# Decode stages of 16 rows placed inside the loop over prompt blocks

## The diff under test

The decode work is cut into five stages, s1 to s5, with buffers of its own where it needs them (`xT_s`, `a2_s`, `acv_s`, `sg_s`, `mixT_s`). Blocks 1 to 5 each emit one stage, after `fe_b(b + 1, 1)` and ahead of the next block's projection; in s4 that projection is emitted inside the decode LayerNorm. In the order of work the v tile and the heads (s2) now stand before the convolution state (s3). The two `th` buffers become one, and `onesb` shrinks to 128 columns. The bodies of the stages are the old tail's code with the new buffers; that tail is gone. Functions shared by both take their buffers from `cx`.

```diff
-        onesb = sb("onesb", [128, NB], BF16)
+        onesb = sb("onesb", [128, 128], BF16)
...
-        th = [sb("th%d" % i, [128, NB]) for i in range(2)]
-        rth = [Res("th%d" % i) for i in range(2)]
+        th0 = sb("th0", [128, NB])
+        th = [th0, th0]
+        rth0 = Res("th0")
+        rth = [rth0, rth0]
...
+        xT_s = sb("xT_s", [128, 8, NS], BF16)
+        a2_s = sb("a2_s", [128, 8, 30 + NS], BF16)
+        acv_s = sb("acv_s", [128, 8, NS], BF16)
+        sg_s = sb("sg_s", [128, 8, NS], BF16)
+        mixT_s = sb("mixT_s", [128, 16, NS], BF16)
+        cx_prompt = dict(xT=xT, rxT=rxT, a2=a2, ra2=ra2, acv=acv, racv=racv, sg2=sg2, rsg2=rsg2, mixT=mixT, rmix=rmix)
+        rsg_s = [Res("sgs%d" % c) for c in range(4)]
+        cx_sample = dict(xT=xT_s, rxT=Res("xT_s"), a2=a2_s, ra2=[Res("a2s%d" % c) for c in range(8)],
+                         acv=acv_s, racv=[Res("acvs%d" % c) for c in range(8)],
+                         sg2=[sg_s, sg_s], rsg2=[rsg_s, rsg_s], mixT=mixT_s, rmix=[Res("mixs%d" % c) for c in range(16)])
+        cx = dict(cx_prompt)
...
-            elif bi == NBLK and tile == 0:
-                load_x(0, nrows=NS, src=xs_d)
-                front_end_a(P=NS)
...
+        def sample_ctx(fn):
+            cx.update(cx_sample)
+            fn()
+            cx.update(cx_prompt)
+
+        def stage_s1():
+            rshift = Res("o")
+            S.op("sp", lambda e: e.dma_start(out=css3[:, 0:29, :], in_=st3[:, 1:30, :]), writes=[rshift],
+                 dma="o_shift")
+            out_res.append(rshift)
+            load_x(0, nrows=NS, src=xs_d)
+            front_end_a(P=NS)
+            front_end_b(0, P=NS, ntok=NS)
+            a_proj_chunks(range(8), n)
+            a_gate_chunks(n, 0)
+            a_in_rows_out(30, n, css3[:, 29, :])
+
+        def stage_s2():
+            mixT_, rmix_ = cx["mixT"], cx["rmix"]
+            v_tile(0, P=n, raw_dst=cvs_d)
+            S.op("act", lambda e: e.activation(out=yb[0][0:n, :], in_=nrm[0:n, 0, :], func=AF.Copy),
+                 reads=[rnrm[0]], writes=[ryb[0]])
+            bk, rb = nb()
+            for c in range(8):
+                S.op("pe", lambda e, bk=bk, c=c: e.transpose(out=bk[:, c * 16:c * 16 + n],
+                                                             in_=yb[0][0:n, c * 128:(c + 1) * 128],
+                                                             identity=ident[0:n, 0:n]),
+                     reads=[ryb[0], rC["ident"]], excl=[rb])
+            S.op("act", lambda e, bk=bk: e.activation(out=tmpb[0][:, 0:8 * n], in_=bk[:, 0:8 * n], func=AF.Copy),
+                 excl=[rb], writes=[rtb])
+            for h in range(8):
+                hb = head_pe(h, n, 0)
+                head_dve(h, n, 0, hb)
+                ui = h % 2
+                S.op("dve", lambda e, h=h: e.tensor_scalar(out=tmpa[:, 0:n], in0=tmpb[0][:, h * n:(h + 1) * n],
+                                                           scalar1=coefA[:, h:h + 1], scalar2=coefB[:, h:h + 1],
+                                                           op0=ALU.mult, op1=ALU.add),
+                     reads=[rtb, rC["coefA"], rC["coefB"]], writes=[rtmpa])
+                S.op("dve", lambda e, h=h, ui=ui: e.tensor_tensor(out=mixT_[:, 8 + h, 0:n], in0=tmpa[:, 0:n],
+                                                                  in1=ug2[ui][:, 0:n], op=ALU.mult),
+                     reads=[rtmpa, rug2[ui]], writes=[rmix_[8 + h]])
+
+        def stage_s3():
+            a2_, ra2_, acv_, racv_ = cx["a2"], cx["ra2"], cx["acv"], cx["racv"]
+            dma_in(xh[0:120, :], cw30_d, rxh, "cw30")
+            bkc, rbc = nb()
+            for g in range(4):
+                S.op("sp", lambda e, g=g: e.dma_start(out=xf[0:120, :], in_=st_d[g * 120:(g + 1) * 120, :]),
+                     writes=[rxf], dma="xf")
+                S.op("dve", lambda e: e.tensor_tensor(out=nrm[0:120, 1, :], in0=xf[0:120, :], in1=xh[0:120, :],
+                                                      op=ALU.mult),
+                     reads=[rxf, rxh], writes=[rnrm[1]])
+                for c in range(8):
+                    S.op("pe", lambda e, g=g, c=c: e.matmul(
+                        out=bkc[:, c * 16 + g * 4:c * 16 + g * 4 + 4], lhsT=nrm[0:120, 1, c * 128:(c + 1) * 128],
+                        rhs=sel[0:120, :], start=True, stop=True, skip_group_check=True),
+                        reads=[rnrm[1], rC["sel"]], excl=[rbc])
+            for c in range(8):
+                ai = c % 2
+                S.op("dve", lambda e, c=c, ai=ai: e.tensor_scalar(
+                    out=acc[ai][:, 0:n], in0=bkc[:, c * 16:(c + 1) * 16], scalar1=cb[:, c:c + 1], scalar2=None,
+                    op0=ALU.add), reads=[rC["cb"]], excl=[rbc], writes=[racc[ai]])
+                S.op("dve", lambda e, c=c, ai=ai: e.scalar_tensor_tensor(
+                    out=acv_[:, c, 0:n], in0=a2_[:, c, 30:30 + n], scalar=wh[:, c * CW + 30:c * CW + 31],
+                    in1=acc[ai][:, 0:n], op0=ALU.mult, op1=ALU.add),
+                    reads=[ra2_[c], rC["wh"], racc[ai]], writes=[racv_[c]])
+
+        def stage_s5():
+            out_proj_tiles([(0, ys_d[0:n, :], n, xs_d, 0)])
+
+        sample_stages = ["s1", "s2", "s3", "s4", "s5"]
+
+        def emit_sample_stage(prompt_aproj=None):
+            if not sample_stages:
+                return False
+            st = sample_stages.pop(0)
+            used = [False]
+            if st == "s1":
+                sample_ctx(stage_s1)
+            elif st == "s2":
+                sample_ctx(stage_s2)
+            elif st == "s3":
+                sample_ctx(stage_s3)
+            elif st == "s4":
+                def mid():
+                    if prompt_aproj is not None:
+                        cx.update(cx_prompt)
+                        prompt_aproj()
+                        cx.update(cx_sample)
+                        used[0] = True
+                sample_ctx(lambda: a_layernorm(n, 1, 0, P=n, mid=mid))
+            elif st == "s5":
+                sample_ctx(stage_s5)
+            return used[0]
 
...
-            if nxt:
-                for pr in range(4):
-                    cs = (2 * pr, 2 * pr + 1)
-                    halo_shift(NB, cs)
-                    a_proj_chunks(cs, NB)
-                if b + 1 == NBLK - 1:
-                    a_in_rows_out(NB, 30, csp_d)
+
+            def next_aproj(b=b, nxt=nxt):
+                if nxt:
+                    for pr in range(4):
+                        cs = (2 * pr, 2 * pr + 1)
+                        halo_shift(NB, cs)
+                        a_proj_chunks(cs, NB)
+                    if b + 1 == NBLK - 1:
+                        a_in_rows_out(NB, 30, csp_d)
+
+            consumed = False
+            if b >= 1:
+                consumed = emit_sample_stage(next_aproj)
+            if not consumed:
+                next_aproj()
...
+        while sample_stages:
+            emit_sample_stage(None)
```

More of the change, by code:

```diff
@@ L435, in front_end_b @@
         def front_end_b(tcol, P=128, ntok=128):
+            xT = cx["xT"]
+            rxT = cx["rxT"]
             for half in range(2):
@@ L461, in a_proj_chunks @@
         def a_proj_chunks(cs, n):
+            a2 = cx["a2"]
+            ra2 = cx["ra2"]
             for c in cs:
@@ L474, in a_gate_chunks @@
         def a_gate_chunks(n, par):
-            sg, rsg = sg2[par], rsg2[par]
+            sg, rsg = cx["sg2"][par], cx["rsg2"][par]
             for c2 in range(4):
@@ L567, in a_layernorm @@
         def a_layernorm(n, ntile, par, P=128, mid=None):
-            sg, rsg = sg2[par], rsg2[par]
+            sg, rsg = cx["sg2"][par], cx["rsg2"][par]
+            acv, racv, mixT, rmix = cx["acv"], cx["racv"], cx["mixT"], cx["rmix"]
             bk, rb = nb()
@@ L700, in head_dve @@
         def head_dve(h, n, ntile, hb):
+            mixT = cx["mixT"]
+            rmix = cx["rmix"]
             bk, rb, gk, grb = hb
@@ L787, in fe_b @@
                 front_end_b(tile * 128)
-            elif bi == NBLK and tile == 0:
-                front_end_b(0, P=NS, ntok=NS)
+        n = NS
+        st3 = st_d.rearrange("(s k) c -> s k c", k=30)
+        css3 = css_d.rearrange("(s k) c -> s k c", k=30)
+        def sample_ctx(fn):
[13 more added lines that the diff above has]
+            a_in_rows_out(30, n, css3[:, 29, :])
@@ L825, in build_program @@
                             for t in range(NT)])
[L827 to L879, removed]
@@ L880, in build_program @@
-        a_layernorm(n, 1, spar, P=n)
-        out_proj_tiles([(0, ys_d[0:n, :], n, xs_d, 0)])
+        while sample_stages:
+            emit_sample_stage(None)
         S.op("sp", None, reads=out_res)
```

## What the kernel has to compute

```python
def _layer(x, conv_buf, chunk_len, norm_g, w_in, conv_w, conv_b, a_ln_g, a_ln_b,
           b_ln_g, b_ln_b, w_s, b_s, w_out):
    n, t, _ = x.shape
    h = _rmsnorm(x, norm_g)
    z = h @ w_in
    a_val, a_gl, a_gate, b_u, b_v, b_gate = jnp.split(
        z, [W_A, 2 * W_A, 3 * W_A, 3 * W_A + W_B, 3 * W_A + 2 * W_B], axis=-1)
    a_in = a_val * jax.nn.sigmoid(a_gl)
    a_seq = jnp.concatenate([conv_buf, a_in], axis=1)
    a_conv = _depthwise_conv_valid(a_seq, conv_w, conv_b)
    a_out = jax.nn.silu(_layernorm(a_conv, a_ln_g, a_ln_b)) * jax.nn.silu(a_gate)
    new_buf = a_seq[:, -(CONV_WIDTH - 1):]
    vn = _layernorm(b_v, b_ln_g, b_ln_b)
    vc = vn.reshape(n, t // chunk_len, chunk_len, B_HEADS, B_HEAD_DIM)
    gated = _spatial_gate(vc, w_s, b_s).reshape(n, t, W_B)
    b_out = b_u * gated * jax.nn.silu(b_gate)
    y = x + jnp.concatenate([a_out, b_out], axis=-1) @ w_out
    return y, new_buf, b_v[:, -chunk_len:]
```

## Baseline

| what | value |
|---|---|
| median of 3 executions | 1153.34 us (1153.18 to 1156.3) |
| the profiled execution's own time | 1157.81 us |
| its span on the slowest core | 1156.3 us |
| PE busy over the span | 787.6 us (68%) |
| PE busy in the 120 us from 660 us on | 101.78 us, clock 0.89 |
| PE busy in the 106.30 us from 1050 us on | 44.09 us, clock 0.66 |
| DVE, ACT, POOL busy over the span | 509.4, 277.5, 83.3 us |
| copy css<-st (DRAM to DRAM, in block 7) | 1856.0 KB, 13.5 us to landing |
| output projection of the decode rows, L742, from 1137.53 us | 8.93 us |

### One profiled run, no edit

One profiled execution on the slowest core, in us unless ns is written; L12 is line 12 of the kernel. 1 busy time (PEld: TensorE's weight loads), 2 busy tenths in 40 slices (PEclk: granted clock), 3 DMA queues, 4 the chain that ended last, 5 costly groups with the idle time before them and its releaser, 6 DMA issues.

```text
span 1156.3 us, 17188 instructions; the slowest of 8 cores (1145.3 to 1156.3 us)
## 1 busy us (share of the span) xinstructions
PE 787.6 (68%) x5942; PEld 560.6 (48%) x5966; DVE 509.4 (44%) x1250; ACT 277.5 (24%) x608; POOL 83.3 (7%) x190
## 2 busy tenths in 40 slices
PE   0000029989788979788888889887988878767124
PEld 0000027776476547645664667366736663653112
DVE  1222302643383329353825481547155615565124
ACT  0000032133123312331233132313231333112112
POOL 6000000000000000001000100010001000100000
PEclk9999999999898889899988998898889988987566
DMA  9999970530352034204420540054005202540320
GB/s 181 165 177 178 190 144 2 164 93 19 91 147 74 19 92 148 72 20 129 127 56 19 164 147 1 19 165 142 5 19 180 71 6 80 174 125 19 92 54 6
DMA packets 44150, 109.11 MB, mean 94 GB/s; under 512 B 4666, under 2 KB 17082, under 8 KB 44032
## 3 DMA queue, kind: packets, MB, share of 16 engines
q1 hardware_dynamic: 24768, 74.32, 22.2%
q0 software_dynamic: 19296, 33.69, 15.6%
HBM read 107.41 MB, written 19.26 MB: 110 GB/s over the span
## 4 chain that ended last, share of the span: by engine, by line
PE 39%; DMA 22%; DVE 15%; issue 10%; ACT 10%; POOL 2%; SPq 1%; DVEq 1%; ACTq 0%; POOLq 0%
PE pb L457 24%; DMA dg_scratch<-s_mixT 7%; PE pb L651 5%; DMA s_dslot<-dg_scratch 5%; PE pb L742 4%; PE pb L541 3%; ACT s_xT L446 3%; DMA s_yb<-x 3%; DVE s_mixT L369 3%; DMA y<-s_yb 3%; DVE s_mixT L627 2%; DMA s_xf<-x 2%; DVE s_tmpb L633 2%; POOL s_small L418 2%; DVE s_acc L555 2%
## 5 line engine op out<-in xcount | busy, mean ns | idle before, releaser
L457 PE MATMUL pb<-s_xT,s_W 128*128 128x256 bf16 (+1 forms) x2880 | 332.5, 277 | 47.0 <-ACT s_xT L446 26.8
L457 PEld LDWEIGHTS pb<-s_xT,s_W 128*128 128x128 bf16 x2880 | 272.4, 104 | 94.7 <-issue 50.0
L541 PE MATMUL pb<-s_a,s_dslot 128*128 128x256 bf16 x1536 | 190.0, 277 | 33.8 <-DMA s_dslot<-dg_scratch 33.7
L541 PEld LDWEIGHTS pb<-s_a,s_dslot 128*128 128x128 bf16 x1536 | 144.3, 99 | 69.3 <-issue 42.5
L742 PE MATMUL pb<-s_WO,s_mixT 128*128 128x512 bf16 (+1 forms) x528 | 145.7, 426 | 33.5 <-DVE s_mixT L627 32.5
L555 DVE SCALAR_TENSOR_TENSOR s_acc<-s_a,s_wh,s_acc 128x256 f32<-128x256 bf16 x320 | 129.5, 477 | 0.1
L742 PEld LDWEIGHTS pb<-s_WO,s_mixT 128*128 128x128 bf16 (+1 forms) x544 | 56.9, 106 | 119.1 <-issue 73.8
L440 PE MATMUL pb<-s_ident,s_xh 128*128 128x128 f32 (+1 forms) x136 | 19.3, 289 | 133.5 <-ACT s_xh L431 133.1
L418 POOL TENSOR_TENSOR s_small<-s_small,s_mhalf 128x1 f32<-128x1 f32 (+2 forms) x60 | 36.5, 608 | 952.6 <-DVE s_small L427 335.1
L440 PEld LDWEIGHTS pb<-s_ident,s_xh 128*128 128x128 f32 (+1 forms) x136 | 15.7, 150 | 136.7 <-issue 136.6
L470 DVE SCALAR_TENSOR_TENSOR s_a<-s_th,pb 128x256 bf16<-128x256 f32 (+1 forms) x72 | 28.1, 393 | 117.9 <-ACT s_th L467 116.6
(11 more groups left out here) (88 smaller groups left out, 594.9 us busy)
## 6 DMA issues: line engine op xcount, KB each, us to landing
s_dslot<-dg_scratch SPq DMA_DIRECT2D x128, 384.0 KB, 5.0
s_W<-w_in POOLq DMA_DIRECT2D x12, 1024.0 KB, 64.4
s_xf<-x SPq DMA_DIRECT2D x17, 512.0 KB, 5.0
s_yb<-x POOLq DMA_DIRECT2D x16, 512.0 KB, 4.0
y<-s_yb POOLq DMA_DIRECT2D x16, 512.0 KB, 5.3
dg_scratch<-s_mixT SPq DMA_DIRECT2D x8, 992.0 KB, 11.3
s_WO<-w_out POOLq DMA_DIRECT2D x4, 1024.0 KB, 132.9
s_xf<-st SPq DMA_DIRECT2D x4, 480.0 KB, 4.1
```

Source lines behind the costliest of these rows:

```text
L457: S.op("pe", lambda e, k=k: e.matmul(out=bk[:, col0:col0 + n], lhsT=W[:, k, fcol:fcol + 128], rhs=xT[:, k, 0:n], start=(k == 0), stop=(k = ...
L541: S.op("pe", lambda e, k=k, sl=sl, k0=k0: e.matmul(out=bk[:, 0:n], lhsT=dslot[:, sl, k - k0, :], rhs=a2[:, c, k:k + n], start=False, stop= ...
```

## A guess before measuring

The prediction took TensorE's program order to bound the middle blocks and latency the tail. About 75 us removed less 70.5 us added left some 4 us of gain: 1150 us, range 1134 to 1167 us.

## Measured

Run time went down by 1.2%.

The changed kernel takes 1143.05 us (median of 10 executions, 1139.49 to 1145.5); the kernel before, run beside it, takes 1155.51 us. The ratio is 0.9881, with a 95% interval of 0.9858 to 0.9905: some 13.8 us faster (11 to 16 us). The forecast was about 4 us.

The account below looks back on a forecast made before the run.

Parts of the forecast that it names:

- That the tail goes, about 75 us: At the end: the latency-bound decode tail goes, about 75 us; a kernel without it would end near 1088 us.
- the state copy: In block 7: the copy that held its last convolution weights back goes, a wait of up to 5.6 us.
- That TensorE's order makes the stages nearly as long in the blocks: In blocks 1 to 5: stages stand in TensorE's order ahead of the next projection, mostly waits, 70.5 us in all.
- That only the 3.39 us wait for s_xT can hide work: Ahead of the next projection: only this wait hides some stage work; s5, 8.93 us of matmuls, costs about 5.5 net.
- the load of the 16 rows: In s1: it queues behind the state copy, 13.5 us to land; with the chain behind it about 21 us.
- The strongest way to the other side: Longer s1 and s3 waits and lower-clock matmuls behind them: 82 us go in, kernel takes 1161 us; 0.34 for slower.
- The sum: Whole kernel: 75 us removed at the end less 70.5 us added in the blocks, some 4 us of gain.

## Review

### Why the prediction was right about the direction and wrong about the size

The main cause of the gain is the place of the decode work. After the last prompt block it was a chain of waits: of the 74.86 us between the last prompt store's issue and the end, TensorE was busy for 25.71 us. With the stages put back behind the loop, and the new buffers and order kept, the kernel took 1154.97 us against 1153.54 before (ratio 1.0003). With no decode work at all it took 1075.4 us. So the decode rows cost some 80 us (75 to 84) where they were and 67.7 us inside the blocks.

**That the tail goes, about 75 us: right.** From the last store's issue to the end it fell from 76.4 to 5.2 us (the forecast had allowed 6 to 7 for what remains), as the mean of eight cores, and block 7 came out 2.3 us shorter, together 73.5. The forecast gave the state copy (the old decode state copied to the output) as the reason for block 7, from one wait of 5.6 us on one core. That is not shown: the 16 rows' norm and transposes left block 7 too, and with all stages put back behind the loop, where the copy still ran beside block 7, the block was already 2.0 us shorter.

**That TensorE's order makes the stages nearly as long in the blocks: right for the stages that wait.** Blocks 1 to 4 grew by 18.7, 9.9, 21.3 and 8.0 us against the kernel without decode work, where 21, 13, 21 and 10 were forecast. The state loop of the third stage kept 23.1 us of waits, where it had 25.8 in the tail.

**That only the 3.39 us wait for s_xT can hide work, so that the output projection (s5) costs 5.5 us net: wrong; this is the step that failed.** Block 5 took 111.0 us with s5 and 111.5 us without decode work. The forecast took the 8.93 us that the output matmuls needed in the tail and took off the wait. Two things were missed. First, the 8.93 us were measured in the tail, where the clock averaged 0.61 (0.79 during these matmuls); inside the block, at 1.00, the same 32 matmuls took 7.07 us. Second, filling the wait also gives back what comes behind it: in the kernel before, the granted clock behind such a wait was 0.50, the 1.2 GHz level, for 3.3 us, and the next projection took 16.01 us in the mean; behind s5 it took 13.98 us in the mean of eight cores, at a clock of 1.00. So s5 is 7.07 less 3.39 less 2.03 us, some 1.6 us by TensorE's rows. The remaining 2 us to the measured -0.5 are not explained; the period of this block differed by 7 us between the cores of the execution without decode work.

This was tested without the decode work. In the kernel before, 16 matmuls put into that wait, with results that nothing reads, made it 17.6 us faster (ratio 0.9847, 0.9809 to 0.9885), 2.5 us for each of seven blocks. 32 of them, as much TensorE work as s5, cost only 1.1 us a block (0.6 to 1.6). The Trainium skill, in "TensorE: Matmul & The Clock Gate", section "HAM oscillation — how this bites in real kernels", describes the same pattern for waits on DMA: each wait between batches of matmuls lets the clock drop, and the next batch starts cold; this case's trace agrees for a wait on ScalarE, with 0.50 behind the wait and 1.00 behind the fill, though 3 of 48 projections ran at full speed behind the same wait.

**The other stages got little back.** On one measure, from the first to the end of the last matmul, the projection took 15.28 us behind the first stage, 15.87 behind the second, 16.45 behind the third and 16.24 behind the fourth (means of eight cores), against 16.17 in the kernel before and 14.15 behind s5. The first four let TensorE wait or run small matmuls right before the projection: a stage that fills the place with waits gives little or nothing back. In s2 the v tile took 3.62 us on every core, where it had taken 4.98 in the tail. In s1 the forecast charged the load of the 16 rows for standing behind the state copy. It did land together with the copy, within 0.3 us on every core, but the copy had been issued some 5 us ahead of it. The load landed 4.5 to 7.7 us after its issue, and ScalarE, busy with the prompt's s_xT until then, waited for it at most 0.9 us.

**The strongest way to the other side, 82 us for the stages, did not come.** It read the slow matmuls behind a wait as an extra cost of the stages. But the kernel before already paid that cost in nearly every block (16.01 us where 13.97 is full speed); the stages could hardly do more than keep it or remove it.

**The sum.** The forecast set 75 us removed against 70.5 added, two large numbers each worked out to a few us, and got 4. By the times some 80 were removed and 67.7 added. The 75 lies at the edge of the interval of the 80. In the traced blocks the stages add 57.4 us, 13.1 less than forecast, of which s5 alone accounts for 6.0; the other 7.1 are spread over s1, s2 and s4 in steps of 2 to 3 us, little more than the spread between cores. The 10.3 us between 57.4 and 67.7 lie in blocks without a stage and in the spread between executions; no run separates them. So s5 is the one term shown to be wrong, and it covers more than half of the 9.8 us between the forecast gain and the measured one; the rest stays open.

### What to carry to other kernels

Before you price work that is moved into a wait, look at the rows behind the wait: where matmuls run slow there, the place is worth the wait and the slow matmuls together, here 3.4 and 2 us. Price the moved rows at the clock of their new place. Work that keeps TensorE busy was nearly free in such a place up to that size (32 matmuls of 7 us cost 1.1 us), while a stage made of waits cost there nearly what it cost at the end (23.1 us of waits where it had 25.8).

### What the runs showed of the hardware

Useless work made this kernel faster: 16 matmuls of 512 columns in each of seven waits of 3.4 us saved 17.6 us of 1153.54. The wait alone is not what it cost: on the core that was read, the clock behind it stood at 0.50 for 3.3 us and then at 0.78 for 4 us before it was 1.00 again, and the projection behind it varied from 13.97 to 16.78 us from block to block. Behind the fill it was 13.96 to 13.98 us every time.
